# The blockwise inverse of an RWKV-7 layer: separate signals for X and its transpose, convolution work placed differently

## The diff under test

The signal of VectorE that an inverse tile is ready is given once for X^T and once for X, and TensorE signals the products `X Q` and `Q X` one by one. The mask for the next level is applied as soon as the level's first product has read the old one, ahead of the adds. TensorE's tap groups are spread two to a level over all five levels, where it was three to a level; VectorE's taps are spread likewise. The turn of the convolution to tokens, its layer norm and the turn back move from the last level into the scan. The two carry matrices are made in one go, with one identity product of 512 columns each, and products of two chunks that use different halves of the rows alternate. ScalarE's copies of U and the square root change places, and so do some PSUM banks.

```diff
--- before.py
+++ after.py
@@ -267,7 +267,15 @@
         TAPS_ODD = (15, 17, 19, 21)
         CONV_BANK = 4
         INV_BANKS = ((0, 1, 2), (3, 7, 5))
-        inv_bank = lambda lv, t: CONV_BANK if lv == 4 and t else INV_BANKS[t][1]
+        CONV_T_BANKS = (4, 7)
+
+        def xiT_count(lv, t):
+
+            return t + 1 if lv < 0 else 19 + t if lv == 4 else 2 * (2 * lv + t) + 3
+
+        def xi_count(lv, t):
+
+            return t + 1 if lv < 0 else 2 * (2 * lv + t) + 4
         TAP_GROUPS = [PE_TAPS[i:i + 4] for i in range(0, len(PE_TAPS), 4)]
 
         def ffn_half(f, kind, b):
@@ -772,18 +780,8 @@
             pe.wait_ge(S.gram_ready, 2)
 
             for lv in range(5):
-                if lv == 4:
-
-                    pe.wait_ge(S.conv_ready, 2)
-                    pe.wait_ge(S.conv_evac, 1)
-                    for t in range(TT):
-                        for c in range(4):
-                            last = nc.tensor.transpose(PS[:, 6 + t, c * P:(c + 1) * P],
-                                                       conv[:, c * T + t * P:c * T + (t + 1) * P], ident)
-                    last.then_inc(S.convT_done, 1)
                 for t in range(TT):
-                    conv_taps(3 * lv + 3 + t)
-                    pe.wait_ge(S.inv_ready, 2 * lv + t + 1)
+                    pe.wait_ge(S.inv_ready, xiT_count(lv - 1, t))
                     blockmul(INV_BANKS[t][0], Loffs[t], XiTs[t], t).then_inc(S.invq_done, 1)
                 if lv < TT:
 
@@ -792,41 +790,56 @@
                     else:
                         pe.wait_ge(S.at_ready, 2)
                     blockmul(6, MTs[lv], V_t[:, lv, :], lv).then_inc(S.ru_done, 1)
-                conv_taps(3 * lv + 5)
                 for t in range(TT):
+                    conv_taps(2 * lv + 3 + t)
                     pe.wait_ge(S.invq_ready, 2 * lv + t + 1)
-                    last = blockmul(inv_bank(lv, t), Xis[t], Qis[t], t)
+                    pe.wait_ge(S.inv_ready, xi_count(lv - 1, t))
+                    blockmul(INV_BANKS[t][1], Xis[t], Qis[t], t).then_inc(S.invx_done, 1)
                     if lv < 4:
-                        last = blockmul(INV_BANKS[t][2], Qis[t], Xis[t], t)
-                    last.then_inc(S.invx_done, 1)
-            pe.wait_ge(S.inv_ready, 12)
+                        blockmul(INV_BANKS[t][2], Qis[t], Xis[t], t).then_inc(S.invx_done, 1)
 
             pairs = [slice(c * P, (c + 1) * P) for c in range(4)]
             half = lambda g: slice(64 * (g % 2), 64 * (g % 2) + 64)
 
             pe.wait_ge(S.ru_ready, 2)
             for t in range(TT):
+                pe.wait_ge(S.inv_ready, xiT_count(4, t))
                 blockmul(t, XiTs[t], RU0[:, t, :], t).then_inc(S.u_done, 1)
                 blockmul(2 + t, XiTs[t], A_t[:, t, :], t).then_inc(S.xa_done, 1)
-            pe.wait_ge(S.cn_ready, 2)
-            for c in range(4):
+
+            def conv_to_tokens():
+
+                pe.wait_ge(S.conv_ready, 2)
                 for t in range(TT):
-                    at = c % 2 * T + t * P
-                    last = nc.tensor.transpose(PS[:, 6 + c // 2, at:at + P], tmp[:, t * 512 + c * P:t * 512 + (c + 1) * P],
-                                               ident)
-            last.then_inc(S.cnT_done, 1)
+                    for c in range(4):
+                        last = nc.tensor.transpose(PS[:, 6 + t, c * P:(c + 1) * P],
+                                                   conv[:, c * T + t * P:c * T + (t + 1) * P], ident)
+                last.then_inc(S.convT_done, 1)
+
+            def conv_to_features():
+
+                pe.wait_ge(S.z_ready, 1)
+                pe.wait_ge(S.cn_ready, 2)
+                for c in range(4):
+                    for t in range(TT):
+                        at = c % 2 * T + t * P
+                        last = nc.tensor.transpose(PS[:, CONV_T_BANKS[c // 2], at:at + P],
+                                                   tmp[:, t * 512 + c * P:t * 512 + (c + 1) * P], ident)
+                last.then_inc(S.cnT_done, 1)
 
             def state_kv(t):
                 for c, cs in enumerate(pairs):
                     for g in range(2 * t, min(2 * t + 2, NCK - 1)):
                         mm(PS[:, 4 + g, cs], K_t[half(g), t, cs], V_t[half(g), t, cs], start=c == 0, stop=False)
 
-            def state_bu(g):
+            def state_bu(gs):
+
                 for c, cs in enumerate(pairs):
-                    last = mm(PS[:, 4 + g, cs], B_t[half(g), g // 2, cs], U0[half(g), g // 2, cs], start=False,
-                              stop=g == 0 and c == 3)
-                if g == 0:
-                    last.then_inc(S.z_done, 1)
+                    for g in gs:
+                        last = mm(PS[:, 4 + g, cs], B_t[half(g), g // 2, cs], U0[half(g), g // 2, cs], start=False,
+                                  stop=g == 0 and c == 3)
+                        if g == 0 and c == 3:
+                            last.then_inc(S.z_done, 1)
 
             def state_gz(g):
 
@@ -836,12 +849,18 @@
                     last = mm(PS[:, 4 + g, cs], GT[:, g - 1, c, :], Zs[g - 1][:, c, :], start=False, stop=c == 3)
                 last.then_inc(S.z_done, 1)
 
-            def carry(g, bank):
-
+            def carries():
+
+                banks = (2, 0)
+                for bank in banks:
+                    mm(PS[:, bank, :].rearrange("p (c d) -> p c d", c=4), ident_r,
+                       ident_r.unsqueeze(1).broadcast_to([P, 4, P]), start=True, stop=False)
                 for c, cs in enumerate(pairs):
-                    mm(PS[:, bank, cs], ident_r, ident_r, start=True, stop=False)
-                    last = mm(PS[:, bank, cs], XA[half(g), g // 2, cs], B_t[half(g), g // 2, cs], start=False, stop=True)
-                last.then_inc(S.gt_done, 1)
+                    for g, bank in zip((1, 2), banks):
+                        last = mm(PS[:, bank, cs], XA[half(g), g // 2, cs], B_t[half(g), g // 2, cs], start=False,
+                                  stop=c == 3)
+                        if c == 3:
+                            last.then_inc(S.gt_done, 1)
 
             def reads(t, bank):
 
@@ -851,7 +870,7 @@
                               RBTs[t][cp:cp + 64, h * 64:(h + 1) * 64], start=True, stop=True)
                 return last
 
-            Y_BANK = [3, 7, 0, 1]
+            Y_BANK = [3, 2, 0, 1]
 
             def rows_own(t):
 
@@ -866,40 +885,39 @@
                             if t == 0 and ch == 0 and h == 7 and rhs is U0:
                                 last.then_inc(S.yc_done, 1)
 
-            def rows_carried(g):
-
-                t, cp = g // 2, 64 * (g % 2)
+            def rows_carried(gs):
+
                 for c, cs in enumerate(pairs):
-                    last = mm(PS[cp:cp + 64, Y_BANK[g], cs], RT[:, t * 512 + c * P + cp:t * 512 + c * P + cp + 64],
-                              Zs[g - 1][:, c, :], start=False, stop=c == 3)
-                last.then_inc(S.yc_done, 1)
-
+                    for g in gs:
+                        t, cp = g // 2, 64 * (g % 2)
+                        last = mm(PS[cp:cp + 64, Y_BANK[g], cs], RT[:, t * 512 + c * P + cp:t * 512 + c * P + cp + 64],
+                                  Zs[g - 1][:, c, :], start=False, stop=c == 3)
+                        if c == 3:
+                            last.then_inc(S.yc_done, 1)
+
+            pe.wait_ge(S.conv_evac, 1)
             state_kv(0)
             pe.wait_ge(S.rounded_ready, 1)
             pe.wait_ge(S.u_ready, 1)
-            state_bu(0)
-            pe.wait_ge(S.xa_ready, 1)
-            carry(1, 2)
-            state_bu(1)
-            pe.wait_ge(S.convY_ready, 4)
-            state_kv(1)
+            state_bu((0, 1))
+            conv_to_tokens()
+            pe.wait_ge(S.xa_ready, 2)
+            carries()
             pe.wait_ge(S.u_ready, 2)
-            state_bu(2)
-            pe.wait_ge(S.xa_ready, 2)
-            carry(2, 0)
             pe.wait_ge(S.gt_ready, 1)
             reads(0, 1)
             reads(1, 1).then_inc(S.rt_done, 1)
+            conv_to_features()
+            state_kv(1)
+            state_bu((2,))
             state_gz(1)
+            pe.wait_ge(S.rt_ready, 2)
             rows_own(0)
-            pe.wait_ge(S.rt_ready, 1)
-            rows_carried(1)
+            rows_carried((1,))
             state_gz(2)
-            pe.wait_ge(S.rt_ready, 2)
             rows_own(1)
-            rows_carried(2)
             pe.wait_ge(S.z_ready, 3)
-            rows_carried(3)
+            rows_carried((2, 3))
 
             pe.wait_ge(S.yc_ready, 4)
 
@@ -1399,35 +1417,34 @@
             for k in range(2, 5):
                 diagonals(k)
             for lv in range(5):
-                if lv == 3:
-                    act.wait_ge(S.conv_mm, len(TAP_GROUPS))
-                    for c in (2, 3):
-                        last = A(conv[:, c * T:(c + 1) * T], PS[:, CONV_BANK, (c - 2) * T:(c - 1) * T], ACT.Identity,
```

(73 more changed lines are left out.)

## The program it belongs to

```python
def conformer_conv(u, conv_w, conv_b, ln_g, ln_b):
    h = u[..., :D_CONV] * jax.nn.sigmoid(u[..., D_CONV:])
    h = lax.conv_general_dilated(
        h, conv_w[:, None, :], window_strides=(1,), padding=[(CONV_WIDTH - 1, 0)],
        dimension_numbers=("NWC", "WIO", "NWC"), feature_group_count=D_CONV) + conv_b
    h = layer_norm(h, ln_g, ln_b)
    return jax.nn.silu(h)

def rwkv7_recurrence(r, w, k, v, kk, a):
...
    def step(S, inp):
        r_t, w_t, k_t, v_t, kk_t, a_t = inp
        s_kk = jnp.einsum("bhvk,bhk->bhv", S, kk_t)
        S = (S * w_t[:, :, None, :]
             - s_kk[..., None] * (kk_t * a_t)[:, :, None, :]
             + v_t[..., None] * k_t[:, :, None, :])
        return S, jnp.einsum("bhvk,bhk->bhv", S, r_t)
...
    y_conv = conformer_conv(p[..., :2 * D_CONV], conv_w[i], conv_b[i], conv_ln_g[i], conv_ln_b[i])
    y_rwkv, v_first = rwkv7_mix(p[..., 2 * D_CONV:], mu, w0[i], w_up[i], a0[i], a_up[i], g_up[i],
                                k_k[i], k_a[i], r_k[i], lnx_g[i], lnx_b[i], v_first, vr0, vr_up)
    y = jnp.concatenate([y_conv, y_rwkv], axis=-1) @ w_out[i]
```

## Baseline

| what | us |
|---|---|
| time, median of 3 runs (lowest to highest) | 1668.27 (1666.89 to 1669.16) |
| the profiled execution: own time, span | 1668.85, 1667.0 |
| TensorE busy | 1591.9 (95%) |
| VectorE, ScalarE, GpSimd busy | 1136.0, 838.3, 108.4 |
| levels of the inverse, first to last product on TensorE | from 126.3 to 191 |
| products with the finished inverse | from 191.8 to 195.8 |
| transposes of the convolution and scan, to its last product | from 195.8 to 220.3 |
| first product of the output projection | 221.5 |

### Profiler output for the unedited kernel

The page is one execution under the profiler, slowest core; times in us unless marked ns, Lnnn a source line. Parts: engine busy times, 40 slices in busy tenths (PEclk is TensorE's granted clock), DMA queues, the critical chain, the costliest instruction groups (busy, mean ns, idle before and its releaser), DMA issues.

```text
span 1667.0 us, 26114 instructions
## 1 busy us (share of the span) xinstructions
PE 1591.9 (95%) x10308; PEld 1388.3 (83%) x10308; DVE 1136.0 (68%) x1415; ACT 838.3 (50%) x1267; POOL 108.4 (7%) x145
## 2 busy tenths in 40 slices
PE   6888899989999999999899999999999999999999
PEld 6777789978888888887788888888889987788887
DVE  4775485558767777675767767766678956667675
ACT  6553255554444644454754444644457657654443
POOL 0258000000000000000000000000000015100000
PEclk9899899999999999999999999999999999999999
DMA  6230025335555454545335454555444541355553
GB/s 259 103 126 2 2 102 189 127 139 196 180 197 178 154 201 176 199 158 177 127 127 202 176 201 177 179 176 201 177 175 153 186 171 74 102 177 192 186 189 113
DMA packets 37075, 263.60 MB, mean 158 GB/s; under 512 B 4224, under 2 KB 4352, under 8 KB 5760
## 3 DMA queue, kind: packets, MB, share of 16 engines
q1 hardware_dynamic: 35712, 257.97, 43.5%
q0 software_dynamic: 704, 2.62, 0.4%
q10 hardware_dynamic: 576, 1.84, 0.3%
HBM read 261.36 MB, written 1.05 MB: 157 GB/s over the span
## 4 chain that ended last, share of the span: by engine, by line
PE 86%; DVE 8%; ACT 5%; issue 1%; DMA 1%; SPq 0%; DVEq 0%; ACTq 0%
PE PS L539 21%; PE PS L469 14%; PE PS L471 13%; PE PS L470 13%; PE PS L540 10%; PE PS L543 3%; PE PS L743 2%; PE PS L542 1%; DVE w_lo L1732 1%; ACT w_hi L1186 1%; PE PS L437 1%; DMA raw_weights<-W 1%; DVE arena L2032 1%; PE PS L553 1%; PE PS L757 1%
## 5 line engine op out<-in xcount | busy, mean ns | idle before, releaser
L1732 DVE TENSOR_TENSOR w_lo<-raw_weights,w_hi 128x1024 fp32r<-128x1024 f32 x488 | 592.9, 1232 | 367.5 <-ACT w_hi L1186 366.8
L1186 ACT ACTIVATE w_hi<-raw_weights 128x1024 fp32r<-128x1024 f32 x488 | 505.8, 1054 | 291.8 <-PE PS L471 141.4
L539 PE MATMUL PS<-h_both,w_hi 128*128 128x512 f32 x1470 | 527.5, 398 | 0.0
L540 PE MATMUL PS<-h_both,w_lo 128*128 128x256 f32 x1470 | 412.5, 281 | 0.0
L539 PEld LDWEIGHTS PS<-h_both,w_hi 128*128 128x128 f32 x1470 | 276.6, 188 | 59.0
L540 PEld LDWEIGHTS PS<-h_both,w_lo 128*128 128x128 f32 x1470 | 277.7, 189 | 8.7
L469 PE MATMUL PS<-h_both,w_hi 128*128 128x256 f32 x560 | 162.6, 290 | 10.1 <-DVE w_lo L1732 7.1
L469 PE MATMUL PS<-w_hi,g_hi 128*128 128x512 f32 x440 | 171.5, 390 | 0.0
L471 PE MATMUL PS<-w_hi,g_lo 128*128 128x512 f32 x440 | 171.2, 389 | 0.0
L470 PE MATMUL PS<-w_lo,g_hi 128*128 128x512 f32 x440 | 171.2, 389 | 0.0
L470 PE MATMUL PS<-h_both,w_hi 128*128 128x256 f32 x560 | 160.7, 287 | 0.0
(11 more groups left out here) (410 smaller groups left out, 1995.0 us busy)
## 6 DMA issues: line engine op xcount, KB each, us to landing
raw_weights<-W SPq DMA_DIRECT2D x244, 1024.0 KB, 4.8
post_gain<-post_gains POOLq DMA_DIRECT2D x3, 512.0 KB, 3.7
x_resid<-x SPq DMA_DIRECT2D x2, 512.0 KB, 6.9
arena<-mem POOLq DMA_DIRECT2D x1, 1024.0 KB, 5.3
out<-x_resid SPq DMA_DIRECT2D x2, 512.0 KB, 2.6
ptab<-cols ACTq DMA_DIRECT2D x1, 857.0 KB, 8.9
ctab<-consts ACTq DMA_DIRECT2D x1, 758.0 KB, 5.9
rtab<-rows ACTq DMA_DIRECT2D x1, 176.0 KB, 12.0
```

What stands on the lines that cost most here:

```text
L539: mm(both_out, hi, h_both[:, :, c, :], start=c == 0, stop=False)
L540: mm(PS[:, bank + j, 0:T], lo, h_hi[:, c, :], start=False, stop=False)
L1186: A(w_hi[:, n % H, :], raw[:, n % (2 * R), :], ACT.Copy).then_inc(S.hi_ready, 1)
L1732: v.tensor_tensor(w_lo[:, n % H, :], raw[:, n % (2 * R), :], w_hi[:, n % H, :].bitcast(F32), ALU.subtract).then_inc(S.lo_ready, 1)
```

## Expected

TensorE was taken as the often starved pacemaker of the levels: 16 to 17 us gained there and some 5 in the scan, 21 in all, less 4 to 5 for low clock and small waits, gave 1652 us, range 1645 to 1660.

## Measured

Faster: a run takes 1.2% less time than it did.

The changed kernel took 1647.33 us (median of 4 runs, 1645.71 to 1649.54) beside 1668.2 us before; the ratio is 0.9875, 95% interval 0.9862 to 0.9887. That is 20.9 us less.

What follows compares the result with a forecast made beforehand.

Steps and rivals of the forecast that it cites:

- added up 21 us: Levels and scan together: 16 to 17 us gained plus some 5 us less, 21 in all at full clock.
- TensorE starved in the levels, 16 to 17 us to gain: Inverse's levels: TensorE paces but waits on ScalarE and VectorE; 49 us against the present 65.5, so 16 to 17 gained.
- The products were put at 1.04 us each: Inverse's levels: 30 products of 1.04 us and 9 tap groups of 1.9 make 48 us of TensorE work.
- the wait at the start: Start of the levels: 1 us of TensorE waiting for a mask, added to 48 us of work.
- Two tap groups to a level hide ScalarE's diagonals: Inverse's levels: two tap groups each, diagonals made a level ahead; before, the third group waited 1.86 us for them.
- VectorE does not take over: Inverse's levels: VectorE has some 8 to 9 us of adds, masks and taps per level against TensorE's 10 to 11.
- The scan, about 5 us less at full clock: From the scan's transposes to the last evacuation: carries in one go, alternated halves and a later pair; some 5 us less.
- the new waits of 1.00 and 1.07 us: Scan: new waits forecast at about 0.8 us before the reads and 0.6 before the transposes to features.
- both runs of carry products at the low clock: Scan: two runs of carry products, each pair costing 0.72 us at the low clock, are replaced by one go.
- Take off 4 to 5 us because dense small products may still meet the low clock: Levels and scan: 4 to 5 us taken off the gain for low clock under denser small products and for small waits.
- the stretch at 0.51 with TensorE wholly busy: Before the change, 202 to 212 us: granted clock 0.51 though TensorE was wholly busy, cited for the low-clock deduction.

## Review

### Why the prediction was right in its time, and where its sum was wrong

The prediction was 1652 us, 1645 to 1660, for a kernel at 1668; measured were 1647.3. The main cause of the outcome is that TensorE no longer waits in the levels of the inverse: 13.2 us of waits there became 2.8. That gave 10.4 us by itself, and with the waits, and with the new form of the carry matrices in the scan, went most of the low clock that had followed them. Summed as 1 minus the granted clock over stretches of 2 us in the levels and the scan, an estimate of its price, the low clock cost 12.0 us before and 1.7 after, which is another 10.3. The carry matrices take 1.8 us at full clock in place of 5.4, and two new waits in the scan take back 2.1. Together these are 22.2 of the 22.6 us between the two profiled executions, so nearly half of the gain is clock.

The time came inside the range although the sum was not made up like that. It added up 21 us and called them full clock, but its terms held clock gains that were neither named nor argued, and they came in because nearly all of the low clock went. That part is luck.

- **TensorE starved in the levels, 16 to 17 us to gain.** The mechanism was right and the size came out, 17.2, but by errors that cancel. Of the 17.2 us, 10.4 are waits, 1.4 are transposes moved away, and 5.4 are the same instructions in less time: work costed at full clock was subtracted from a stretch that had lost 6.9 us to low clock. The present stretch was taken as 65.5 us with eight tap groups in it and the new one as 49 with nine; with nine in both it was 67.4 before and 50.2 after. The products were put at 1.04 us each and take 0.98 (27 of them and nine tap groups in 43.0 us without a gap), which is some 2.4 us too much in all; the wait at the start was put 1.8 too low.
- **Which part frees the levels.** The prediction did not split the gain. With the masks, the separate signals and a part of VectorE's taps moved ahead in the kernel before, and nothing else, the time fell by 12 us (ratio 0.9924, 0.9908 to 0.9941), where I had expected 4. The waits that this removes are 5.8 us; the rest is clock in the levels and in the scan behind. With both adds and the mask put back behind each tile's last product in the changed kernel, it took 5.5 us more, with four waits of 1.06 to 1.52 us. With TensorE waiting for both adds, but the mask and the add for X^T left ahead of that last product, no wait came back and no difference clear of the interval. So what matters is to leave one operation of VectorE behind the last product instead of three; the mask is about half of that, by the 0.60 us between operations, and no run moved it alone.
- **Two tap groups to a level hide ScalarE's diagonals.** Right, no such wait is left. The price was mis-sized: I gave 1 us to the start of the first level, and it is a wait of 2.83, because the tap group that used to stand between the two first products is gone. With the taps three to a level again, the levels took 56.5 us against 50.2 to 51.8, but the whole kernel only 2.3 us more with overlapping intervals; the levels' part is shown by the trace, the time's by no clear margin.
- **VectorE does not take over.** Right: from 137 to 175.8 us TensorE was busy without a gap, and VectorE for 29.8 of these 38.8 us.
- **The scan, about 5 us less at full clock.** The total was 5.3, but this step was wrong: nearly all of it is clock. The scan lost 5.1 us to low clock before and none after. At full clock the new form of the carry matrices saves 3.6 us, and against it stand the new waits of 1.00 and 1.07 us (0.8 and 0.6 were forecast) and 1.1 us of transposes moved in, which leaves some 0.4. The forecast priced both runs of carry products at the low clock, where one took 0.72 us; in the first run it took 0.41 (below), and only the second met the low clock. How long the low clock lasts there varies by itself or with what ran ahead: the same scan behind changed levels took 22.1 us and lost 1.7, in one profiled execution each.

```profile
199.03 0.41 PE PS L843 x2
```

- **Take off 4 to 5 us because dense small products may still meet the low clock.** This step failed, and it is the whole miss of 4.7 us. The low clock did not come back but for 1.7 us at the start of the levels, during and behind the wait of 2.83. I read the stretch at 0.51 with TensorE wholly busy as a sign that density brings it on; the densest stretch, 38.8 us without a gap, ran at 1.00.
- **Not tried.** The move of the convolution's norm into the scan was not run by itself. With it still in the last level, and masks and signals changed, the transposes there waited 1.87 us; with it in the scan that wait is gone and the two new ones are there.

What the low clock followed is seen by what stood ahead. Before, after waits in the levels:

```profile
160.50:164.00 3.50, 1.64 (x35) 1.50 (x34) 3.23 (x5) 1.76 (x5) 3.11 (x6) 1.00 0.01 2
164.00:168.00 4.00, 4.00 (x56) 3.45 (x57) 0.00 (x0) 0.84 (x2) 1.48 (x3) 0.59 0.00 0
```

TensorE was busy 1.64 of 3.5 us and then ran 4 us at a mean of 0.59 of full clock. This agrees with the Trainium skill, "TensorE: Matmul & The Clock Gate", section "HAM oscillation — how this bites in real kernels", which tells of waits between bursts of products after which TensorE is throttled again and each burst begins at the low clock. The waits of its example are longer, about 3 to 5 us; the one here was 1.86. Not every wait did so: of the three waits of 1.86 us before, two were followed by low clock, and the four of 1.06 to 1.52 us with both adds and the mask behind the last product were not.

In the scan the low clock followed the carry matrices in each of the three kernels that set an identity product of 128 columns ahead of every half-row product, with TensorE on record as busy, and in none of the five that set two wide identities first. With that form put back alone, the clock was 0.51 for 12 us and the kernel took 3.7 us more; with the wide identities first and the products not alternated, the clock stayed at 1.00. The Trainium skill, "TensorEngine Tiling (Array Packing)", section "Key Properties", says that changing the tiling mode drains TensorE. The trace agrees as far as a product of a half-row operand took 0.41 us right behind an identity and 0.22 in a row of its own kind. That such drains look like idleness to the clock gate would join the two, but no run shows it; it stays open.

### What to carry to other kernels

Where two engines hand a chain to and fro, move off the handover whatever does not need the last product: a mask and an add of 0.6 us each, done ahead of it, freed the wait of each level, while a second signal back to TensorE gave nothing that shows. Do not set a narrow identity product ahead of every half-row product; wide identities first, then the half-row products, took 1.8 us in place of 5.4. And when a stretch is costed from rows, write down the granted clock of both sides: the waits of 1.86 to 3.94 us here cost their length and, in most cases, some 1.7 us again in the clock of the products behind them.

### What was not expected of the hardware

The same instructions were faster or slower by what stood ahead of them: a group of eight tap records took 1.9 us at full clock and 3.4 behind a wait of 1.86 us; the unchanged scan of before took 24.5 or 22.1 us. The granted clock fell to 0.51 for 12 us with 11.0 us of TensorE busy in it, right behind 6 us in which the records show no idle time at all.
